# The first shift and scale products: all on the matrix engine in four column tiles, in place of three quarters on VectorE

## The chip, the core and the metric

The kernel runs on one NeuronCore of a Trainium2 chip, as one launch. The metric is the device time of one execution in microseconds (us), from start to end on that core. Smaller is better. Beside the timed runs there is one execution that was recorded by the hardware profiler; its span (first to last instruction) is given with it, and all rows shown below come from that one execution. The engines are called PE (TensorE: matmuls; PEld is its loading of weights), DVE (VectorE), ACT (ScalarE), POOL (GpSimd) and SP (SyncE, which here only issues transfers).

## What is computed

A transformer-like trunk of depth 1 on 256 rows of width 2048, in float32. Ahead of each of its two halves, and at the end, the normalised rows are modulated: `h * (1 + scale) + shift`, where shift, scale and the gates are slices of one product of a conditioning vector with a large matrix. Cut to what matters here:

```python
c_act = jax.nn.silu(c)                               # (1, 2048)
mod = c_act @ w_ada[l] + b_ada[l]                    # (1, 6 * 2048)
sh1, sc1, gt1, sh2, sc2, gt2 = jnp.split(mod, N_MOD, axis=-1)
h = modulate(rms_norm(x, g_mix[l]), sh1, sc1)        # needs sh1, sc1
proj = h @ w_in[l] + b_in[l]                         # the first big product
...                                                  # attention, retention, w_out, conv GLU
fmod = c_act @ w_final_ada + b_final_ada
```

The change is about `sh1` and `sc1` alone: 4096 columns of `w_ada`, 2048 deep, 33.6 MB. Nothing of the first big product can start before part of them is known.

## The kernel before

All products with the 2048-wide activations run on PE. Each weight tile is loaded by SP into `raw` as float32, rounded by ACT into `whi` (`hi`), and the rest is put by DVE into `wlo` (`lo`); `columns` and `tokens` then multiply in three passes (lines 1168 to 1170). A step is one such 128 by 1024 weight tile; a step of `columns` is 24 matmuls of 256 columns.

The modulation vectors are made in 16 **jobs** of 1024 output columns. Jobs 0 to 3 are `sh1` and `sc1`: job j has 512 columns of the shift and the 512 matching ones of the scale, which is what four of the 16 depth tiles k of the first big product need. A job is cut into 16 **units** k of 512 KB (`load_unit`, issued by POOL, line 406), each 128 partitions by 1024 numbers; unit k of the job is the weight's rows `16 p + k`, to be multiplied by `c_act[:, k]`. For jobs 0 to 3 the units go round a ring of eight slots: four in `ada_raw` and four in `arena`. POOL, in order, issues the load of a slot when its former unit has been used.

In jobs 0 to 3 a unit is used in one of two ways. Unit 0, 4, 8 and 12 go to PE (`ada_unit`, line 1220): two matmuls with the one column `c_act[:, k:k+1]` as weights and 512 columns each, into one row of PSUM banks 5 and 6. The twelve others go to DVE (`ada`, line 750): `acc += unit * c_act[:, k]`, one instruction over 128 by 1024. When all are in, `pe_row` (line 766) adds PE's row to row 0 of `acc`, where the bias already stands, and `sum_columns` (line 1203) sums `acc` over its partitions by eight matmuls with `ones`, which also turns the result into columns. `mod_cols` (784, 786) puts it into `mod_col`, ACT modulates four tiles k (`modulate`, 481 and 484), DVE makes their low parts (`h_lo`, 795), and four steps of `columns` run. So the stage is a cycle, once for each of the four jobs. In PE's order one cycle is: `sum_columns(job)`, one `ada_unit` of the next job, then four steps with an `ada_unit` of the next job after each of the first three. In DVE's order the twelve rows of the next job are spread between the low parts.

SP loads the first six chunks (1 MB, two steps each) of `w_in`, one each time that a fourth slot has landed; the next chunk, with the key and value weights, waits until the last unit of job 3 is in (`sp.wait_ge(ada_in[7], 16 * 2 * JOB_SH2)`), and with it come the last four steps and the rest of the kernel. POOL goes on with job 4 (`four_units`) behind job 3.

Of the kernel before, what the change touches and what calls it, by code (L numbers as in the profile page):

```python
# [62 lines left out]
def build(nc, x, c, w_ada, b_ada, g_mix, w_in, b_in, sinks, w_out, g_ffn, w_up, w_conv, b_conv,  # L63
          w_down, w_final_ada, b_final_ada, g_final, rot, decay, masks, eye, out):
    ctx = ExitStack()
    with ctx:
# [19 lines left out]
        c_act = sb("c_act", [P, KT])  # L86
        g_col = sb("g_col", [P, 2, KT])
# [59 lines left out]
        ada_pe = sem("ada_pe")  # L147
        ada_red = sem("ada_red")
# [78 lines left out]
        def rows_before(job):  # L227

            return 13 * job if type(job) is int and job < JOB_SH2 else KT * job - 3 * JOB_SH2
# [19 lines left out]
        def mod_parts(job):  # L249

            if job < JOB_SH2:
                return [(1, 4 * job, 4, 0), (0, 4 * job, 4, 4)]
            return [(3 if job < JOB_SC2 else 2, 8 * (job % 2), 8, 0)]
# [113 lines left out]
        def _(pool):  # L367
# [12 lines left out]
            def start_acc(job):  # L380
# [9 lines left out]
                if job < JOB_SH2:  # L390
                    src = b_ada[0:1, 0:2 * D].rearrange("a (s n) -> a s n", s=2)[:, :, col:col + 512]
                    pool.dma_start(a[0:1, :].rearrange("a (s n) -> a s n", s=2), src).then_inc(bias_in, 16)
# [15 lines left out]
            def eight_units(job, turn):  # L408

                for i in range(2 * RING):  # L410

                    if i % RING == 0 and (job or turn):
                        pool.wait_ge(ada_pe, turn * 2 + (RING * job + i // RING - 1))
                    elif job or turn:
                        pool.wait_ge(ada_acc, turn * 7 + (rows_before(job) - 6 + i - 1 - i // RING))
                    load_unit(job, turn * 8 + i, i)

            def four_units(job, turn):

                for i in range(RING):  # L420
                    if job == JOB_SH2 and type(turn) is int:

                        pool.wait_ge(*((ada_acc, rows_before(3) + 6 + i) if i else (ada_pe, 4 * RING - 1)))
# [4 lines left out]

            start_acc(0)
            nc.gpsimd.memset(ones[:, :], 1.0).then_inc(ones_ready, 1)  # L430

            def next_acc(job):

                pool.wait_ge(bias_in, 16 * (job + 1))
# [22 lines left out]
        def _(act):  # L457
# [36 lines left out]
            nc.scalar.activation(c_act[:, :], c_act[:, :], ACT.Silu).then_inc(cact_ready, 1)  # L494
            act.wait_ge(x_in, 32)
# [233 lines left out]
        def _(dve):  # L729
# [22 lines left out]
            def ada(job, k):  # L752
                if k == 0:
                    dve.wait_ge(bias_in, 16 * (job + 1))
                dve.wait_ge(ada_in[ada_slot(job, k)], ada_value(job, k))
                before = rows_before(job) + (k - 1 - k // RING if job < JOB_SH2 else k)
                if before:
                    dve.wait_ge(ada_acc, before)
                ada_row(acc[:, acc_of(job), :], ada_of_slot(ada_slot(job, k)), c_act[:, k:k + 1])

            def pe_row(job):

                dve.wait_ge(ada_pe, RING * (job + 1))
                dve.wait_ge(ada_acc, rows_before(job) + 12)
                a = acc[0:1, acc_of(job), :].rearrange("p (b n) -> p b n", b=2)
                nc.vector.tensor_tensor(a, a, ps[0:1, 5:7, :], ALU.add).then_inc(ada_acc, 1)

            def ada_turn(job, buf, turn, i):

                if i == 0:  # L770
                    dve.wait_ge(bias_in, job * 16 + 16)
# [4 lines left out]
            def mod_cols(job, bank, col0):  # L776
# [3 lines left out]
                for kind, k, count, col in parts:  # L780
                    src = ps[:, bank, col0 + col:col0 + col + count]
# [22 lines left out]
            dve.wait_ge(cact_ready, 1)  # L804
            for k in (1, 2, 3):
                ada(0, k)
            dve.wait_ge(ssq_ready, 2)
            rstd_of(rstd[:, 0:2], ssq[:, 0:2], D)
            ada(0, 5)
# [3 lines left out]
            for b, k in ((1, 6), (3, 7), (5, 9), (7, 10)):  # L813
                ada(0, k)
# [3 lines left out]
            ada(0, 11)  # L818
            ada(0, 13)

# [5 lines left out]
            ada(0, 14)  # L826
            ada(0, 15)
            pe_row(0)
            dve.wait_ge(cols_ready, 4)

            for job in range(4):
                nxt = [k for k in range(KT) if k % RING] if job < 3 else []
                for k in nxt[:1]:
                    ada(job + 1, k)
# [4 lines left out]
                for i in range(4):  # L839
# [6 lines left out]
                    for k in nxt[1 + 2 * i:3 + 2 * i]:  # L846
                        ada(job + 1, k)
# [669 lines left out]
```

## Time and profile before

| | us |
|---|---|
| median of 3 runs (1274.79 to 1275.76) | 1274.95 |
| the profiled execution, first to last instruction | 1273.8 |
| jobs 0 to 3 and the first steps, up to PE's restart with the key weights | 128.7 |
| PE busy in the span | 1213.5 |
| DVE busy in the span | 936.9 |
| ACT busy in the span | 590.4 |
| moved by transfers, over the span | 343.02 MB |

The profile's page gives the busy time of each engine, the chain of waits that ended last, and the costliest groups of instructions. Behind it stand views of the trace: the timeline (start, duration, engine, line, operation, and in brackets how long the engine sat idle before and what ended that), busy times, granted clock and transfers of chosen stretches, and the chain of waits in order of time. The time of the runs lies 1.15 us above the span. PE is busy nearly all of the time after 133 us, and is not before it, so that the first 130 us are a stage with limits of its own.

### The profile page before, as it was taken

The numbers are of one execution on the slowest core, as the hardware profiler recorded it, in microseconds if no ns is written. First come the engines' busy times: TensorE is split into PE (matmuls) and PEld (weight loads), VectorE is DVE, ScalarE is ACT, GpSimd is POOL, SyncE is SP. The second block draws the span as 40 slices with busy tenths as digits, with TensorE's granted clock in tenths as the row PEclk, the third lists the DMA queues.
The fourth block names the chain that finished last, engine by engine and source line by source line (L and its number), as shares of the span: only waits on it lengthen the run. The fifth ranks groups of instructions, "written<-read, shape, count | busy, mean of one in ns | idle before, by whom it ended". The sixth has DMA issues, their size and how long they took to land.

```text
span 1273.8 us, 22235 instructions
## 1 busy us (share of the span) xinstructions
PE 1213.5 (95%) x7871; PEld 1081.0 (85%) x7871; DVE 936.9 (74%) x1106; ACT 590.4 (46%) x848; POOL 173.1 (14%) x293
## 2 busy tenths in 40 slices
PE   4877999999999998999999999999999999999995
PEld 2555989987888787999999999999999987887884
DVE  5786778789688895467777767777655575778886
ACT  3231636354335445644544445445454455545442
POOL 5543111111121120000100101000000001010000
PEclk8897999999899997999999999999999999999998
DMA  9999988788698994577878787877555456887851
GB/s 360 375 391 330 339 300 285 249 305 308 257 339 304 340 359 161 167 258 272 282 264 287 261 284 263 281 268 277 188 175 193 170 198 249 286 295 253 321 214 66
DMA packets 117092, 343.02 MB, mean 269 GB/s; under 512 B 9670, under 2 KB 12200, under 8 KB 116400
## 3 DMA queue, kind: packets, MB, share of 16 engines
q1 hardware_dynamic: 79232, 206.19, 46.7%
q0 software_dynamic: 37376, 134.30, 28.8%
q10 hardware_dynamic: 432, 1.84, 0.4%
q8 instruction: 32, 0.52, 0.2%
q14 instruction: 20, 0.16, 0.0%
HBM read 340.20 MB, written 2.10 MB: 269 GB/s over the span
## 4 chain that ended last, share of the span: by engine, by line
PE 85%; DVE 6%; DMA 5%; ACT 2%; issue 2%; POOL 1%; POOLq 0%; ACTq 0%; DVEq 0%
PE ps L1168 27%; PE ps L1170 26%; PE ps L1169 26%; DMA ada_raw<-in_w_ada 3%; DVE acc L750 2%; DMA arena<-in_w_ada 1%; DVE wlo L740 1%; PE ps L1211 1%; PE ps L1292 1%; DMA raw<-in_w_in 1%; PE ps L1304 0%; DVE xb L1020 0%; DVE arena L1018 0%; PE ps L1329 0%; PE ps L1220 0%
## 5 line engine op out<-in xcount | busy, mean ns | idle before, releaser
L1168 PE MATMUL ps<-hhi,whi 128*128 128x256 f32 x1824 | 523.7, 287 | 13.3 <-DVE wlo L740 10.4
L1169 PE MATMUL ps<-hlo,whi 128*128 128x256 f32 x1824 | 518.9, 284 | 0.0
L1170 PE MATMUL ps<-hhi,wlo 128*128 128x256 f32 x1824 | 518.8, 284 | 0.0
L470 ACT ACTIVATE whi<-raw 128x1024 fp32r<-128x1024 f32 x248 | 262.6, 1059 | 346.6 <-PE ps L1170 345.1
L745 DVE TENSOR_TENSOR wlo<-raw,whi 128x1024 fp32r<-128x1024 f32 x248 | 303.0, 1222 | 134.1 <-ACT whi L470 132.1
L1168 PEld LDWEIGHTS ps<-hhi,whi 128*128 128x128 f32 x1824 | 353.9, 194 | 32.4 <-issue 26.6
L1169 PEld LDWEIGHTS ps<-hlo,whi 128*128 128x128 f32 x1824 | 354.1, 194 | 0.0
L1170 PEld LDWEIGHTS ps<-hhi,wlo 128*128 128x128 f32 x1824 | 353.9, 194 | 0.0
L750 DVE SCALAR_TENSOR_TENSOR acc<-ada_raw,c_act,acc 128x1024 f32<-128x1024 f32 (+1 forms) x216 | 276.2, 1279 | 24.5 <-DMA ada_raw<-in_w_ada 20.6
L1168 PE MATMUL ps<-whi,hhi 128*128 128x512 f32 x608 | 242.4, 399 | 1.7 <-ACT arena L531 1.0
L1170 PE MATMUL ps<-whi,hlo 128*128 128x512 f32 x608 | 237.7, 391 | 0.0
L1169 PE MATMUL ps<-wlo,hhi 128*128 128x512 f32 x608 | 237.6, 391 | 0.0
L463 ACT ACTIVATE whi<-raw 128x1024 fp32r<-128x1024 f32 x132 | 138.5, 1059 | 197.2 <-PE ps L1170 125.7
L740 DVE TENSOR_TENSOR wlo<-raw,whi 128x1024 fp32r<-128x1024 f32 x132 | 160.5, 1220 | 57.3 <-ACT whi L463 56.8
L406 POOL DMA_DIRECT2D ada_raw<-in_w_ada x160 | 91.0, 569 | 535.3 <-DVE acc L750 504.9
L1168 PEld LDWEIGHTS ps<-whi,hhi 128*128 128x128 f32 x608 | 114.9, 189 | 27.4 <-issue 1.8
L1169 PEld LDWEIGHTS ps<-wlo,hhi 128*128 128x128 f32 x608 | 114.8, 189 | 24.4 <-issue 1.2
L1170 PEld LDWEIGHTS ps<-whi,hlo 128*128 128x128 f32 x608 | 114.7, 189 | 24.3
L1100 DVE TENSOR_TENSOR hlo<-arena,hhi 128x256 fp32r<-128x256 f32 x88 | 37.3, 424 | 61.0 <-ACT hhi L701 60.8
L406 POOL DMA_DIRECT2D ada_raw<-in_w_final_ada x64 | 33.9, 530 | 317.3 <-DVE acc L750 316.6
L1068 DVE SCALAR_TENSOR_TENSOR arena<-ps,conv_col,arena (+1 forms) x88 | 41.9, 479 | 7.3 <-DVE arena L1068 7.1
L388 POOL MEMSET acc<- 128x1024 f32 x16 | 15.5, 968 | 174.8 <-PE ps L1211 167.4
(130 smaller groups left out, 637.5 us busy)
## 6 DMA issues: line engine op xcount, KB each, us to landing
raw<-in_w_up SPq DMA_DIRECT2D x176, 512.0 KB, 4.4
ada_raw<-in_w_ada POOLq DMA_DIRECT2D x160, 512.0 KB, 6.1
raw<-in_w_down SPq DMA_DIRECT2D x44, 1024.0 KB, 6.7
raw<-in_w_in SPq DMA_DIRECT2D x40, 1024.0 KB, 7.4
ada_raw<-in_w_final_ada POOLq DMA_DIRECT2D x64, 512.0 KB, 5.8
arena<-in_w_ada POOLq DMA_DIRECT2D x32, 512.0 KB, 9.6
raw<-in_w_out SPq DMA_DIRECT2D x16, 1024.0 KB, 7.7
xb<-in_x SPq DMA_DIRECT2D x2, 1024.0 KB, 6.2
```

The source lines that it names most:

```text
L388: nc.gpsimd.memset(a, 0.0).then_inc(acc_zero, 1)
L406: pool.dma_start(dst, src).then_inc(ada_in[slot], 16)
L463: nc.scalar.activation(whi[:, step % RING, :], raw_of(step), ACT.Copy).then_inc(hi_ready, 1)
L470: nc.scalar.activation(whi[:, i % RING, :], raw_of(step0 + i), ACT.Copy).then_inc(hi_ready, 1)
L740: nc.vector.tensor_tensor(wlo[:, step % RING, :], raw_of(step), whi[:, step % RING, :], ALU.subtract).then_inc(lo_ready, 1)
L745: nc.vector.tensor_tensor(wlo[:, i % RING, :], raw_of(step0 + i), whi[:, i % RING, :], ALU.subtract).then_inc(lo_ready, 1)
L750: nc.vector.scalar_tensor_tensor(a, w, c_col, a, ALU.mult, ALU.add).then_inc(ada_acc, 1)
L1068: nc.vector.scalar_tensor_tensor(slot(d), bank(d), conv_col[:, bass.ds(tile + (2 - d) * FT, 1)], slot(d), ALU.mult, ALU.add).then_inc(glu_ ...
L1100: nc.vector.tensor_tensor(hlo[:, i, :], actT[:, bass.ds(tile * S, S)], hhi[:, i, :], ALU.subtract).then_inc(hlo_ready, 1)
L1168: nc.tensor.matmul(out_ap, lhs[0], rhs[0], start=start, stop=False, skip_group_check=skip)
L1169: nc.tensor.matmul(out_ap, lhs[0], rhs[1], start=False, stop=False, skip_group_check=skip)
L1170: return nc.tensor.matmul(out_ap, lhs[1], rhs[0], start=False, stop=True, skip_group_check=skip)
```

## The change

Units of jobs 0 to 3 are no longer used by DVE. All 16 go to PE, two at a time: `ada_pair(job, n)` takes units 2n and 2n+1 and issues four matmuls of 512 columns whose weights are 32 columns wide (`c_pad[:, k, :]`: the wanted column and 31 of zeros) and whose outputs stand in partitions 0, 32, 64 and 96 of one PSUM bank (5 or 6, by the job's parity): four column tiles of the array. `pe_rows` adds the bank to the `acc` tile (now zeros with the bias in rows 0 and 32), 128 by 512; `sum_columns` of these jobs has four matmuls with `pick` (two columns of zeros and ones) in place of eight with `ones`. POOL frees slots two by two, by `ada_pe` alone. It also fills `c_pad` and `pick`, and loads the bias by two transfers in place of one, ahead of the first unit's load. `mod_cols` reads the columns of shift and scale from alternating places.

```diff
@@ POOL
-                    if i % RING == 0 and (job or turn):
-                        pool.wait_ge(ada_pe, turn * 2 + (RING * job + i // RING - 1))
-                    elif job or turn:
-                        pool.wait_ge(ada_acc, turn * 7 + (rows_before(job) - 6 + i - 1 - i // RING))
+                    if i % 2 == 0 and (job or turn):
+                        pool.wait_ge(ada_pe, turn * RING + (PAIRS * job - RING + i // 2 + 1))
                     load_unit(job, turn * 8 + i, i)
...
+            nc.gpsimd.memset(c_pad[:, :, :], 0.0).then_inc(pad_zero, 1)
             start_acc(0)
             nc.gpsimd.memset(ones[:, :], 1.0).then_inc(ones_ready, 1)
+            nc.gpsimd.memset(pick[:, :], 0.0).then_inc(ones_ready, 1)
+            pool.wait_ge(ones_ready, 2)
+            for j in range(4):
+                nc.gpsimd.memset(pick[32 * j:32 * (j + 1), j % 2:j % 2 + 1], 1.0).then_inc(ones_ready, 1)
+            pool.wait_ge(ones_ready, 6)
@@ ACT
+            nc.scalar.activation(c_pad[:, :, 0], c_act[:, :], ACT.Copy).then_inc(cact_ready, 1)
@@ DVE
+            def pe_rows(job):
+
+                dve.wait_ge(bias_in, bias_value(job))
+                dve.wait_ge(ada_pe, PAIRS * (job + 1))
+                a = acc[:, acc_of(job), 0:512]
+                nc.vector.tensor_tensor(a, ps[:, 5 + job % 2, :], a, ALU.add).then_inc(ada_acc, 1)
...
-                    for k in nxt[1 + 2 * i:3 + 2 * i]:
-                        ada(job + 1, k)
-                for k in nxt[9:]:
-                    ada(job + 1, k)
                 if job < 3:
-                    pe_row(job + 1)
+                    pe_rows(job + 1)
@@ PE
-                for i in range(8):
+                for i in range(4 if job < JOB_SH2 else 0):
+                    last = nc.tensor.matmul(ps[:, bank, col0 + 2 * i:col0 + 2 * i + 2],
+                                            acc[:, acc_of(job), i * P:(i + 1) * P], pick[:, :], start=True, stop=True)
+                for i in range(0 if job < JOB_SH2 else 8):
...
+            def ada_pair(job, n):
+
+                for j in range(2):
+                    k = 2 * n + j
+                    slot = ada_slot(job, k)
+                    pe.wait_ge(ada_in[slot], ada_value(job, k))
+                    for b in range(2):
+                        row = 32 * (2 * j + b)
+                        last = nc.tensor.matmul(ps[row:row + 32, 5 + job % 2, :], c_pad[:, k, :],
+                                                ada_of_slot(slot)[:, b * 512:(b + 1) * 512],
+                                                start=n == 0, stop=True, skip_group_check=True)
                 last.then_inc(ada_pe, 1)
...
-            ada_unit(0, 0)
-            ada_unit(0, 1)
+            for n in range(4):
+                ada_pair(0, n)
...
-            ada_unit(0, 2)
-            ada_unit(0, 3)
+            for n in range(4, 8):
+                ada_pair(0, n)
...
                 sum_columns(job, 7, 8 * job)
-                if job < 3:
-                    ada_unit(job + 1, 0)
...
                     columns(AQ_STEPS[k] % RING, k, k == 0, lambda b: ps[:, b, :])
-                    if job < 3 and i < 3:
-                        ada_unit(job + 1, i + 1)
+                    if job < 3:
+                        ada_pair(job + 1, 2 * i)
+                        ada_pair(job + 1, 2 * i + 1)
```

PE's order around the sum of job 0, before; L1220 is `ada_unit`, L1203 `sum_columns`, L1168 and L1169 the start of the first step:

```order
L1246 MATMUL ps<-ident,arena 128x8 x2
L1220 MATMUL ps<-ada_raw,c_act 1x512 x2
L1220 MATMUL ps<-arena,c_act 1x512 x2
L1203 MATMUL ps<-ones,acc 128x1 x8
L1220 MATMUL ps<-ada_raw,c_act 1x512 x2
L1168 MATMUL ps<-hhi,whi 128x256
L1169 MATMUL ps<-hlo,whi 128x256
```

The same place after; L1224 is `ada_pair`, L1202 `sum_columns`, L1167 and L1168 the start of the first step:

```order
L1251 MATMUL ps<-ident,arena 128x8 x2
L1224 MATMUL ps<-ada_raw,c_pad 32x512 x8
L1224 MATMUL ps<-arena,c_pad 32x512 x8
L1202 MATMUL ps<-pick,acc 128x2 x4
L1167 MATMUL ps<-hhi,whi 128x256
L1168 MATMUL ps<-hlo,whi 128x256
```

Between the sum and the first step there stood a unit of the next job, and there stands nothing now; the next job's first units come behind the step.

PE's order behind the first step of job 0, before:

```order
L1169 MATMUL ps<-hlo,whi 128x256
L1170 MATMUL ps<-hhi,wlo 128x256
L1220 MATMUL ps<-arena,c_act 1x512 x2
L1168 MATMUL ps<-hhi,whi 128x256
L1169 MATMUL ps<-hlo,whi 128x256
```

And after:

```order
L1168 MATMUL ps<-hlo,whi 128x256
L1169 MATMUL ps<-hhi,wlo 128x256
L1224 MATMUL ps<-ada_raw,c_pad 32x512 x8
L1167 MATMUL ps<-hhi,whi 128x256
L1168 MATMUL ps<-hlo,whi 128x256
```

Two matmuls (one unit) have become eight (two pairs, four units), and so behind each of a job's four steps.

DVE's order from the end of job 0's rows to its first low part of weights, before; L750 is `ada`, L766 `pe_row`, L784 and L786 `mod_cols`, L795 `h_lo`, L740 `lo`:

```order
L750 SCALAR_TENSOR_TENSOR acc<-arena,c_act,acc 128x1024 [waits ada_acc,ada_in7]
L766 TENSOR_TENSOR acc<-acc,ps 1x1024 [waits ada_acc,ada_pe]
L750 SCALAR_TENSOR_TENSOR acc<-ada_raw,c_act,acc 128x1024 [waits ada_acc,ada_in1,cols_ready]
L784 COPY mod_col<-ps 128x4 [waits ada_red]
L786 SCALAR_TENSOR_TENSOR mod_col<-ps,g_col 128x4 [waits dve_link]
L795 TENSOR_TENSOR hlo<-arena,hhi 128x256 [waits hhi_ready] x2
L740 TENSOR_TENSOR wlo<-raw,whi 128x1024 [waits hi_ready]
L750 SCALAR_TENSOR_TENSOR acc<-ada_raw,c_act,acc 128x1024 [waits ada_acc,ada_in2]
```

And after; L781 is `pe_rows`:

```order
L781 TENSOR_TENSOR acc<-ps,acc 128x512 [waits ada_pe,bias_in]
L799 COPY mod_col<-ps 128x4 [waits ada_red,cols_ready]
L801 SCALAR_TENSOR_TENSOR mod_col<-ps,g_col 128x4 [waits dve_link]
L810 TENSOR_TENSOR hlo<-arena,hhi 128x256 [waits hhi_ready] x2
L757 TENSOR_TENSOR wlo<-raw,whi 128x1024 [waits hi_ready]
L810 TENSOR_TENSOR hlo<-arena,hhi 128x256 [waits hhi_ready]
```

The rows of `acc` are gone from between them, the one that stood ahead of `mod_cols` and waited for a unit of the next job included.

## Rows read from the trace of the kernel before

**Rows 1.** Page, part 1: busy us, share of the span, instructions.

```profile
PE 1213.5 (95%) x7871; PEld 1081.0 (85%) x7871; DVE 936.9 (74%) x1106; ACT 590.4 (46%) x848; POOL 173.1 (14%) x293
```

**Rows 2.** Stretches: length; busy PE, PEld, DVE, ACT, POOL; granted clock, DMA share, GB/s.

```profile
30.00:40.00 10.00, 7.88 (x24) 3.31 (x22) 6.19 (x10) 3.50 (x4) 5.77 (x8) 0.73 0.93 342
60.00:70.00 10.00, 7.08 (x45) 5.03 (x44) 6.58 (x7) 2.32 (x3) 3.63 (x6) 0.94 1.03 393
100.00:110.00 10.00, 9.78 (x46) 7.69 (x47) 9.69 (x11) 0.36 (x1) 3.28 (x6) 0.68 0.71 258
110.00:120.00 10.00, 10.00 (x61) 6.62 (x60) 8.98 (x8) 0.00 (x0) 6.47 (x10) 1.00 0.97 341
```

**Rows 3.** Chain that ended last, around the stage's end: start, us, what.

```profile
110.67 7.02 DMA arena<-in_w_ada
117.71 8.50 DMA raw<-in_w_in
...
128.69 0.55 PE ps L1168
```

**Rows 4.** Timeline, starts of job sums on PE: start, us, idle before.

```profile
66.68 1.92 PE L1203 MATMUL ps<-ones,acc 128*128 128x1 f32 x16 [2.92 <-DVE acc L766]
...
120.60 1.92 PE L1203 MATMUL ps<-ones,acc 128*128 128x1 f32 x16
```

**Rows 5.** Timeline of DVE and PE, from job 0's last unit to step 1.

```profile
23.39 0.69 DVE L816 COPY arena<-ps 128x512 f32<-128x512 f32 x1 [0.93 <-PE ps L1237]
...
35.06 1.28 DVE L750 SCALAR_TENSOR_TENSOR acc<-arena,c_act,acc 128x1024 f32<-128x1024 f32 x1 [0.93 <-DMA arena<-in_w_ada]
...
41.03 3.57 PE L1220 MATMUL ps<-ada_raw,c_act 128*1 128x512 f32 x4
41.14 0.16 DVE L784 COPY mod_col<-ps 128x4 f32<-128x4 f32 x1
...
45.26 0.36 PE L1168 MATMUL ps<-hhi,whi 128*128 128x256 f32 x1 [0.65 <-DVE wlo L740]
...
48.29 1.88 PE L1220 MATMUL ps<-arena,c_act 128*1 128x512 f32 x4
50.09 0.39 PE L1168 MATMUL ps<-hhi,whi 128*128 128x256 f32 x1
```

**Rows 6.** Stretches with PE's clock low or PE idle; columns as in rows 2.

```profile
96.20:106.30 10.10, 8.10 (x28) 5.41 (x27) 8.23 (x11) 3.74 (x8) 2.90 (x4) 0.50 0.97 352
...
122.90:128.60 5.70, 0.00 (x0) 0.00 (x0) 1.28 (x2) 1.06 (x1) 0.00 (x0) 0.54 1.08 376
128.70:133.20 4.50, 4.50 (x21) 4.50 (x22) 2.35 (x5) 4.25 (x8) 0.00 (x0) 0.50 1.03 380
```

**Rows 7.** Chain that ended last, the first step of job 2 and its unit.

```profile
100.22 0.55 PE ps L1168
...
105.68 2.17 PE ps L1220 x4
```

**Rows 8.** Timeline of PE, attention scores: one head alone, then parts of two.

```profile
161.65 0.92 PE L1292 MATMUL ps<-arena 64*128 64x128 f32 x4
...
255.49 0.93 PE L1292 MATMUL ps<-arena 64*128 64x256 f32 x6
```

**Rows 9.** The six of them by line: durations ns, first and last start, forms.

```profile
L1292 PE MATMUL ps<-arena x6: 272/376/480, 255.5 to 256.0; 64*128 64x256 f32 x4, 64*128 64x128 f32 x2
```

**Rows 10.** By line: `ada_unit`'s loading of weights (min/median/max ns).

```profile
L1220 PEld LDWEIGHTS ps<-ada_raw,c_act x32: 79/82/128, 10.1 to 111.7; 128*1 128x1 f32 x32
```

**Rows 11.** Timeline of POOL and ACT at the start.

```profile
0.87 0.95 POOL L388 MEMSET acc<- 128x1024 f32 x1 [0.29 <-POOLq L1507]
...
2.91 2.95 POOL L406 DMA_DIRECT2D ada_raw<-in_w_ada  x4
...
8.78 1.91 ACT L500 ACTIVATE arena<-xb 128x2048 f32<-128x2048 f32 x1 [2.48 <-DMA xb<-in_x]
```

**Rows 12.** Timeline of POOL: the last four loads of job 3.

```profile
108.51 2.88 POOL L406 DMA_DIRECT2D arena<-in_w_ada  x4 [3.50 <-PE ps L1220]
```

More of the change, by code:

```diff
@@ L86, in build @@
         c_act = sb("c_act", [P, KT])
+        c_pad = sb("c_pad", [P, KT, 32])
+        pick = sb("pick", [P, 2])
         g_col = sb("g_col", [P, 2, KT])
@@ L147, in build @@
         ada_pe = sem("ada_pe")
+        pad_zero = sem("pad_zero")
         ada_red = sem("ada_red")
@@ L227, in rows_before, with bias_value @@
         def rows_before(job):
-            return 13 * job if type(job) is int and job < JOB_SH2 else KT * job - 3 * JOB_SH2
+            return job if type(job) is int and job < JOB_SH2 else KT * job - 15 * JOB_SH2
+        def bias_value(job):
+            return 32 * (job + 1) if type(job) is int and job < JOB_SH2 else 16 * job + 16 * (JOB_SH2 + 1)
+        PAIRS = KT // 2
         def ada_slot(job, k):
@@ L779, in mod_cols @@
                 parts = mod_parts(job)
-                for kind, k, count, col in parts:
-                    src = ps[:, bank, col0 + col:col0 + col + count]
+                for kind, k, count, cols in parts:
+                    src = ps[:, bank, col0:col0 + 8][:, cols]
                     dst = mod_col[:, kind, k:k + count]
@@ L812, in _ @@
                 nc.vector.tensor_scalar(xn1[:, t, :], xb[:, t, :], rstd[:, t:t + 1], None, ALU.mult).then_inc(xn_ready, 1)
-            for b, k in ((1, 6), (3, 7), (5, 9), (7, 10)):
-                ada(0, k)
+            dve.wait_ge(cact_ready, 2)
+            for b in (1, 3, 5, 7):
                 dve.wait_ge(xt_ps, b + 1)
@@ L825, in _ @@
                 nc.vector.tensor_copy(dst, ps[:, 4, col:col + count]).then_inc(cols_ready, 1)
-            ada(0, 14)
-            ada(0, 15)
-            pe_row(0)
+            pe_rows(0)
             dve.wait_ge(cols_ready, 4)
             for job in range(4):
-                nxt = [k for k in range(KT) if k % RING] if job < 3 else []
-                for k in nxt[:1]:
-                    ada(job + 1, k)
                 if job == 3:
@@ L1212, in sum_rows @@
                                      start=True, stop=True).then_inc(done, 1)
-            def ada_unit(job, turn):
-                k = turn * RING
-                slot = ada_slot(job, k)
-                pe.wait_ge(ada_in[slot], ada_value(job, k))
-                for b in range(2):
-                    last = nc.tensor.matmul(ps[0:1, 5 + b, :], c_act[:, k:k + 1], ada_of_slot(slot)[:, b * 512:(b + 1) * 512],
-                                            start=turn == 0, stop=True, skip_group_check=True)
+            def ada_pair(job, n):
+                for j in range(2):
+                    k = 2 * n + j
[6 more added lines that the diff above has]
+                                                start=n == 0, stop=True, skip_group_check=True)
                 last.then_inc(ada_pe, 1)
-            pe.wait_ge(cact_ready, 1)
-            ada_unit(0, 0)
-            ada_unit(0, 1)
+            pe.wait_ge(cact_ready, 2)
+            for n in range(4):
+                ada_pair(0, n)
             pe.wait_ge(rows_in, 16 * 9)
```

36 lines of the change are left out of this document (12 added, 24 removed).

## The prediction

> **What bounds the kernel now.** I read the page first: PE is busy 95% of the span [rows 1], so whatever delays PE's dense part delays the end. The change touches only jobs 0 to 3, so I then asked for the stage's own limit, in the table of stretches. Where the transfers run full, as in the row at 60 us (share 1.03, 393 GB/s), PE and DVE are both idle for a third of the time: DVE looks crowded in other stretches, but it is not the limit. The transfers are short of full in the three other rows, at 342, 258 and 341 GB/s [rows 2]. Against 391 that is (49 + 133 + 50) x 10 / 391 = 5.9 us of lost transfer time, and this is all that a faster use of the units can win back.
>
> The end of the stage is in the chain of waits: the last unit's load, issued at 110.67, lands 7.02 us later (117.7); SP then loads the key weights, which are there 8.50 us later; PE starts again at 128.69 [rows 3], 11.0 us behind the last unit. From there on PE does not stop. So the time follows **the landing of the last unit**, one to one.
>
> A cycle of one job took (120.60 - 66.68) / 2 = 27.0 us [rows 4]. The transfers alone need as much: 16 units of 512 KB and two chunks of 1024 KB are 10.49 MB, at 391 GB/s 26.8 us. The cycle therefore stands at the transfers' limit, and the change can hardly shorten it; the question is whether it lengthens it.
>
> **What is removed.** 48 rows of `acc` on DVE, 1.28 us each [rows 5], 61 us of work; also the row of the next job ahead of `mod_cols`. On the path to the end they count for little, since the transfers hide them. Their waits held POOL up only briefly. I take nothing for it beyond the 5.9 us above.
>
> **What is added at the start.** POOL has to fill `c_pad` and `pick` and to issue a second bias load before the first unit's load, which stood at 2.91, 2.04 us after the first memset; the added pieces are of the same kinds, so 0 to 2.1 us. Its cover is the load of x, which landed at 8.78 [rows 11] and gets the transfers to itself meanwhile. I take 0.5, because two transfers of 1 MB alone may not fill all engines. ACT's copy into `c_pad` lies in its wait for x. PE now takes units 0 to 7 ahead of the transposes of x, not two of them; its second half begins about when it did, since DVE, without rows of `acc`, copies the transposes out sooner. I cost this at nothing; without that cover it is the 0.69 us of such a copy [rows 5].
>
> **What a cycle costs PE now.** Every use of a unit is now on PE, in PE's order, so a cycle is a sum along PE:
>
> - The job's sum and what follows. `pe_rows`, 128 by 512 out of PSUM: 0.7, by the copy of that size [rows 5]. `sum_columns`: half of 1.92 [rows 4], 1.0. Hops 0.3. From `mod_cols` at 41.14 to the first step at 45.26: 4.1 [rows 5]. Together 6.1 us, in which PE has only the 1.0.
> - Four steps, from 45.26 to 48.29 each [rows 5]: 4 x 3.03 = 12.1.
> - The clock. In job 0 the step ran at full speed, behind a unit that kept PE at work for 3.57 us next to `mod_cols` [rows 5]. That unit is no longer there. What PE does after a pause, the other rows show: at 100.22 a step began and took 5.46 us [rows 7], in a stretch granted 0.50 (1.2 GHz) until 106.3, six us after PE had resumed; and again, after 5.7 us of idling, 0.50 for 4.5 us [rows 6]. With 5 us nearly empty in each cycle I expect the first step at 1.2 GHz each time: 5.46 - 3.03 = 2.4. Bounds: 0, as in job 0, and 3.0, half of the six us.
> - Four times two pairs. One unit took 48.29 to 50.09, 1.80 us: its two float32 matmuls are four records, 0.43 apart, and 0.09 [rows 5]. Two pairs are 16 records. One behind the other: 16 x 0.43 + 0.1 = 6.95. Four side by side: 4 x 0.43 + 0.1 = **1.8**.
>
> No column tiles run side by side in this trace, but row tiles do: one head's two scores (768 columns of records, one half of the rows) took 0.92 us, and three scores of two heads (1280 columns, both halves, [rows 9]) took 0.93 [rows 8]. At 0.43 us per 512 columns the 1280 in line would have taken 0.43 longer than the 768. They ran fully side by side, so I stand near the lower end. I add 0.4, as four first weight loads at 0.08 to 0.13 us [rows 10] may stand bare: d = 2.2.
>
> So a cycle is 6.1 + 12.1 + 2.4 + 4 x 2.2 = **29.4 us**, above the transfers' 27.0. PE has become the limit, by a little.
>
> **The sum.** Job 0's last unit landed at 35.06 [rows 5]; its pair at 1.2 GHz, two rounds of 0.85, ends at 36.8. Three cycles later, at 125.0, job 3's last pair ends. The slot of the last unit is free when half of that job's pairs are used: two steps and two sets of pairs earlier, 2 x (3.03 + 2.2) = 10.5, at 114.5. From there to its landing: POOL restarted at 108.51 with four loads [rows 12], the last landed 9.2 us later [rows 3]; two loads alone, by the bytes, 9.2 - 2 x 1.34 = 6.5. Here two of the four go out a pair earlier: I take 7. It lands at 121.5, against 117.7: +3.8, and with the start +4.3 us. The profiled span is 1273.8 and the runs' median 1.15 above it; set on the median, 1274.95 + 4.3 = **1279.3 us**. The sum moves by 10 us for each us of d (12 in three cycles less 2 in the last half): d of 1.8 gives 1275.3, and 2.5 gives 1282.3. The clock's bounds, three cycles of -2.4 or +0.6, give 1272.1 or 1281.1.
>
> The Trainium skill, "TensorE: Matmul & The Clock Gate", Part 3 (packing small matmuls), gives 3.07 times for four row tiles and 2.38 for three column tiles; by 3.07 d would be an estimated 2.3 and the sum 1280.3. No run here shows four column tiles yet.
>
> **Rivals.**
>
> *The transfers stay full (ends on the other side).* If PE keeps 2.4 GHz through the first step, the cycle is 27.0 and d at 1.8 makes it 25.4; from 27.0 downwards the transfers decide again. The ring of eight slots holds 8 x 1.34 + 2.7 = 13.4 us of transfers, the first pair of the next job frees its slots 6.1 + 3.03 + 1.1 = 10.2 us after the last, so nothing runs dry, and the lost 5.9 us come back: 1269.1 at best, 1270.5 likely. For it: the 61 us off DVE, and that job 0's step did run fast. Against: PE's pause in each cycle, which was filled before.
>
> *The tiles overlap by one record only.* A tile's second record waits for its first; if that holds up the records queued behind it, each starts with the second of the tile before, and two pairs take nine rounds: 9 x 0.43 + 0.1 = 3.95. The cycle is 36.4, half a job 14.0, and the last unit lands at 36.8 + 109.2 - 14.0 + 7 = 139.0: +21.3 and 0.5, **1296.8**. Against it: in that order the six scores would have taken 0.21 us longer than they did.
>
> The same part of the Trainium skill's page has matmuls start and end strictly in program order; by that rule this rival is what happens. The rows on the scores disagree with it for row tiles.
>
> *No overlap: the change doesn't do what it says.* Column tiles need each their own stream of data, where row tiles share one; d = 6.95, the cycle 48.4, and job 0's units alone, eight in line behind the transposes, put its end at about 47. Job 3's last pair ends at 47 + 145 = 192, PE restarts about 194 in place of 128.7: +65, **1340**.
>
> **How the numbers follow.** My forecast 0.62, the transfers full 0.17, overlap by one record 0.14, no overlap 0.07. The range of 8 in 10 leaves out the last and the outer part of the first rival and of the second: 1270.5 to 1297. The forecast's own range, by d, the clock and the load's 6.5 to 9.2, is 1275 to 1284. About 0.2% of the time, 2.55 us, is what a measurement can tell from none, so the same is 1272.4 to 1277.5. Of the forecast's 0.62 a third lies in it (0.20), the rest is slower (0.42); of the full transfers 0.15 is faster and 0.02 the same; the two others are slower. Faster 0.15, same 0.22, slower 0.63.
>
> **What the profile after would show.** Right: sums of jobs 0 to 3 about 29 us apart; eight matmuls of a pair within about 1 us at full clock; the first step of each job at 0.50; gaps in the transfers in the first step of each job; the last unit in at about 121 and PE's restart near 132. Wrong: sums 27 us apart with transfers full throughout (first rival), pairs of 1.9 us (second) or 3.5 us (third). What would make the forecast wrong beside these is a loss at the start: the first unit landing more than 2 us later than at 10.1.

## The result, and the profile after

The changed kernel takes 1287.65 us (median of 4 runs, 1286.91 to 1290.68) beside 1275.36 for the kernel before (median of 4). The ratio given with the runs is 1.0108, 95% interval 1.0086 to 1.013; it is not the quotient of the two medians, which is 1.0096, and in the runs below the two also differ by up to 0.16%. Timed again, beside further runs of the kernel before, it came to 1.0104 (1.0086 to 1.0121). The forecast was 1279.3, so slower was right and the size was not: +12.3 us against +4.35.

The profiled execution of the changed kernel took 1290.68 us, the longest of the four, with a span of 1289.0; in the second profile (below, `e12_changed_again`) the span is 1286.1. On the page, PE's busy time is what it was [rows 1], in a longer span:

```profile
PE 1215.5 (94%) x8031; PEld 1080.1 (84%) x8031; DVE 875.1 (68%) x1058; ACT 590.5 (46%) x849; POOL 174.7 (14%) x303
```

DVE lost the 61 us that were expected, and nothing came of it. The stretches answer to [rows 2]: length; busy PE, PEld, DVE, ACT, POOL; granted clock, DMA share, GB/s.

```profile
40.00:50.00 10.00, 5.77 (x32) 5.57 (x36) 6.39 (x10) 4.74 (x10) 0.28 (x1) 0.54 0.90 345
50.00:60.00 10.00, 10.00 (x84) 6.69 (x80) 0.00 (x0) 2.12 (x2) 6.33 (x9) 1.00 0.64 225
...
80.00:90.00 10.00, 10.00 (x75) 7.30 (x74) 2.51 (x3) 2.12 (x2) 2.82 (x4) 0.84 0.43 152
90.00:100.00 10.00, 10.00 (x80) 6.67 (x74) 0.00 (x0) 0.00 (x0) 5.66 (x8) 1.00 0.97 364
...
110.00:120.00 10.00, 8.57 (x49) 6.71 (x50) 5.36 (x7) 1.50 (x4) 1.16 (x2) 0.63 0.24 91
120.00:130.00 10.00, 10.00 (x84) 6.96 (x83) 0.00 (x0) 0.00 (x0) 7.63 (x13) 1.00 0.97 343
```

Measured as in the prediction against 391 GB/s, these six stretches lose (46 + 166 + 239 + 27 + 300 + 48) x 10 / 391 = 21.1 us of transfers. Before it was 5.9. The difference, 15.2 us, is nearly the whole of the later restart: PE resumes behind the stage at 144.43 instead of 128.69 [rows 3], 15.7 us later. The transfers stop once in each cycle. The job sums (timeline of PE; start, us, what) answer to [rows 4]:

```profile
38.90 1.84 PE L1202 MATMUL ps<-pick,acc 128*128 128x2 f32 x8 [0.95 <-DVE acc L781]
72.59 1.84 PE L1202 MATMUL ps<-pick,acc 128*128 128x2 f32 x8 [0.95 <-DVE acc L781]
102.71 1.02 PE L1202 MATMUL ps<-pick,acc 128*128 128x2 f32 x8 [0.96 <-DVE acc L781]
135.47 1.02 PE L1202 MATMUL ps<-pick,acc 128*128 128x2 f32 x8 [0.95 <-DVE acc L781]
```

(135.47 - 38.90) / 3 = 32.2 us a cycle, against 27.0 before and 29.4 forecast. The column tiles themselves did what was hoped. Two pairs, timeline of PE:

```profile
49.83 1.92 PE L1224 MATMUL ps<-ada_raw,c_pad 128*32 128x512 f32 x16
51.68 0.39 PE L1167 MATMUL ps<-hhi,whi 128*128 128x256 f32 x1
```

Sixteen records, 49.83 to the next step at 51.68: 1.85 us, close to the 1.8 of four rounds.

The chain of waits (start, us, what) shows how a cycle is held, here from job 2's first pairs to the restart:

```profile
87.56 7.72 DMA ada_raw<-in_w_ada
95.29 10.49 DMA raw<-in_w_in
...
106.77 1.04 ACT whi L477
107.81 0.50 ACT arena L495
...
111.43 0.55 PE ps L1167
...
116.89 2.11 PE ps L1224 x16
...
125.88 7.54 DMA arena<-in_w_ada
133.44 8.51 DMA raw<-in_w_in
...
144.43 0.55 PE ps L1167
```

POOL's load of the fourth slot lands at 95.29; only then does SP issue the job's second weight chunk, which lands at 105.78; ACT makes `hi` of it ahead of `modulate`, in its own order; so the first step begins at 111.43, and only the pair behind it frees a slot for POOL. It is a loop: **late pair, late unit, late chunk, late step, late pair**. From the restart on these two profiles hardly differ: 1289.0 - 144.43 = 1144.6 us, before 1273.8 - 128.69 = 1145.1. In the profiles of the runs below this rest is between 1141 and 1146 us, in no order that follows the kernels, and why is open. A difference of some 4 us between two spans therefore says nothing of the stage; the restart and the medians do.

### The profile page after: what moved, and what is told of

It is laid out like the page before. It is cut to its first block, busy times and chain, and to the rows that moved or that the text cites. A ratio compares the mean times of both kernels' runs of the same rounds, so it can differ in the third digit from the quotient of the medians.

```text
span 1289.0 us, 22449 instructions
## 1 busy us (share of the span) xinstructions
PE 1215.5 (94%) x8031; PEld 1080.1 (84%) x8031; DVE 875.1 (68%) x1058; ACT 590.5 (46%) x849; POOL 174.7 (14%) x303
## 3 DMA queue, kind: packets, MB, share of 16 engines
q10 hardware_dynamic: 432, 1.84, 0.4%
## 4 chain that ended last, share of the span: by engine, by line
PE 81%; DMA 7%; DVE 5%; issue 3%; ACT 2%; POOL 1%; POOLq 0%; ACTq 0%; DVEq 0%
PE ps L1167 26%; PE ps L1169 25%; PE ps L1168 25%; DMA arena<-in_w_ada 3%; DMA ada_raw<-in_w_ada 2%; DVE acc L767 2%; DMA raw<-in_w_in 1%; DVE wlo L757 1%; PE ps L1224 1%; PE ps L1213 1%; PE ps L1296 1%; DMA acc<-in_b_ada 1%; PE ps L1308 0%; DVE xb L1019 0%; DVE arena L1017 0%
## 5 line engine op out<-in xcount | busy, mean ns | idle before, releaser
L1167 PE MATMUL ps<-hhi,whi 128*128 128x256 f32 x1824 | 525.3, 288 | 27.0 <-DVE wlo L757 24.0
L1168 PE MATMUL ps<-hlo,whi 128*128 128x256 f32 x1824 | 520.3, 285 | 0.0
L1169 PE MATMUL ps<-hhi,wlo 128*128 128x256 f32 x1824 | 520.2, 285 | 0.0
L1167 PEld LDWEIGHTS ps<-hhi,whi 128*128 128x128 f32 x1824 | 355.5, 195 | 40.7 <-issue 35.8
L1168 PEld LDWEIGHTS ps<-hlo,whi 128*128 128x128 f32 x1824 | 355.6, 195 | 0.0
L1169 PEld LDWEIGHTS ps<-hhi,wlo 128*128 128x128 f32 x1824 | 355.2, 195 | 0.0
L767 DVE SCALAR_TENSOR_TENSOR acc<-ada_raw,c_act,acc 128x1024 f32<-128x1024 f32 (+1 forms) x192 | 245.9, 1281 | 10.4 <-DMA ada_raw<-in_w_ada 5.0
L1167 PE MATMUL ps<-whi,hhi 128*128 128x512 f32 x608 | 242.0, 398 | 3.2 <-DVE wlo L757 2.0
L1169 PE MATMUL ps<-whi,hlo 128*128 128x512 f32 x608 | 237.6, 391 | 0.0
L1168 PE MATMUL ps<-wlo,hhi 128*128 128x512 f32 x608 | 237.5, 391 | 0.0
L1167 PEld LDWEIGHTS ps<-whi,hhi 128*128 128x128 f32 x608 | 114.6, 189 | 29.6 <-issue 3.9
L1169 PEld LDWEIGHTS ps<-whi,hlo 128*128 128x128 f32 x608 | 114.6, 188 | 24.4
L1168 PEld LDWEIGHTS ps<-wlo,hhi 128*128 128x128 f32 x608 | 114.5, 188 | 24.1 <-issue 1.2
L781 DVE TENSOR_TENSOR acc<-ps,acc 128x512 f32<-128x512 f32 x4 | 2.8, 692 | 70.9 <-PE ps L1224 70.9
```

What stands on the lines that cost most here:

```text
L767: nc.vector.scalar_tensor_tensor(a, w, c_col, a, ALU.mult, ALU.add).then_inc(ada_acc, 1)
L1167: nc.tensor.matmul(out_ap, lhs[0], rhs[0], start=start, stop=False, skip_group_check=skip)
L1168: nc.tensor.matmul(out_ap, lhs[0], rhs[1], start=False, stop=False, skip_group_check=skip)
L1169: return nc.tensor.matmul(out_ap, lhs[1], rhs[0], start=False, stop=True, skip_group_check=skip)
```

## The experiments

Two theories were set against each other. R: the ring of slots runs dry, since the next job's first pairs were put *behind the first step*, where the kernel before had a unit ahead of it. S: PE's sum of work, with all the units on it, is too long. A third, C, takes the clock of the first step alone. The ratios that follow are to the kernel before, on the same chip.

**The first pairs ahead of the step.**

```
                 sum_columns(job, 7, 8 * job)
+                if job < 3:
+                    ada_pair(job + 1, 0)
+                    ada_pair(job + 1, 1)
...
-                    if job < 3:
-                        ada_pair(job + 1, 2 * i)
-                        ada_pair(job + 1, 2 * i + 1)
+                    if job < 3 and i < 3:
+                        ada_pair(job + 1, 2 * i + 2)
+                        ada_pair(job + 1, 2 * i + 3)
```

> The changed kernel, with the first two pairs of the next job put behind sum_columns, ahead of the first step, and the other three sets behind steps 0 to 2; all else as changed. Theory R (the ring runs dry): POOL's slots come free only through pairs, and the next job's first pairs stand behind 6 us of boundary and a first step, so the transfers stop once in each cycle. Then here the sums come 27 to 28 us apart, no stretch of 10 us from 40 to 110 us lies under 330 GB/s, the last unit lands at 113 to 119 and the time is 1271 to 1276. Theory S (the sum along PE limits, 29.4 us and more a cycle, wherever the pairs stand): sums stay 29 to 33 us apart and the time within 3 us of 1287.6. Theory C (only the clock of the first step): the first step falls to 3.1 us since PE has work in its pause, cycles of 30 us, 1280 to 1283.

Measured: 1269.6 us, ratio 0.9969 (0.9952 to 0.9986): 0.3% faster than the kernel before, and just below the low end of what theory R asked for. The sums of jobs 0 to 2, two stretches, the weakest between 40 and 110 us among them, and the last unit:

```profile
37.23 1.02 PE L1202 MATMUL ps<-pick,acc 128*128 128x2 f32 x8 [0.96 <-DVE acc L781]
66.10 0.95 PE L1202 MATMUL ps<-pick,acc 128*128 128x2 f32 x8
93.76 0.95 PE L1202 MATMUL ps<-pick,acc 128*128 128x2 f32 x8
```

```profile
50.00:60.00 10.00, 9.40 (x68) 6.30 (x71) 0.00 (x0) 2.12 (x2) 6.30 (x9) 1.00 1.03 389
...
100.00:110.00 10.00, 10.00 (x84) 6.96 (x83) 2.80 (x4) 0.00 (x0) 6.75 (x11) 1.00 1.00 367
```

```profile
105.79 6.93 DMA arena<-in_w_ada
```

A cycle is 28.3 us from sum to sum (the sum now also waits its turn behind a step), the transfers are full, and the last unit lands at 112.72 where before it was 117.7. Theory S falls: the same work on the same engine, in another order, is 1.4% faster than the changed kernel. R foresaw the fed ring, but the move does a second thing: the pairs give PE work in its pause, and the first steps behind them took 3.1, 4.3 and 3.0 us, where they had taken 4.9, 5.1 and 5.4 in the changed kernel. Two runs below, half the dose and the clock, take the two apart.

**The same move, made backwards on the kernel before.** Here DVE keeps its three quarters of the rows, and PE's one unit in four is moved.

```
                 sum_columns(job, 7, 8 * job)
-                if job < 3:
-                    ada_unit(job + 1, 0)
...
                     columns(AQ_STEPS[k] % RING, k, k == 0, lambda b: ps[:, b, :])
+                    if job < 3 and i == 0:
+                        ada_unit(job + 1, 0)
                     if job < 3 and i < 3:
                         ada_unit(job + 1, i + 1)
```

> The kernel before, with one thing changed: the next job's unit 0, which PE took behind sum_columns, now stands behind the first step, ahead of unit 1. VectorE keeps its rows. Theory R: POOL refills its slots in order and slot 0 is the first, so the whole ring waits for that one unit through the boundary and the first step, whatever VectorE has done: gaps in the transfers in each cycle, 3 to 5 us of it, cycles of 29 to 32 us, and the time goes up by 6 to 12 us, to a ratio of 1.005 to 1.009. The rival (it was the use of all units by PE, its clock and its sum, that made the changed kernel slow): one unit in sixteen moved is worth at most 1 us a cycle, a ratio within 0.9985 to 1.002.

Measured: 1289.0 us, ratio 1.0133 (1.0109 to 1.0157), more than theory R asked for and as slow as the changed kernel. Its first two sums, and its stretches:

```profile
37.68 2.33 PE L1203 MATMUL ps<-ones,acc 128*128 128x1 f32 x16 [3.81 <-DVE acc L766]
71.38 1.92 PE L1203 MATMUL ps<-ones,acc 128*128 128x1 f32 x16 [2.84 <-DVE acc L766]
```

```profile
50.00:60.00 10.00, 10.00 (x52) 5.67 (x51) 5.32 (x6) 2.11 (x2) 7.30 (x11) 1.00 0.62 199
80.00:90.00 10.00, 10.00 (x50) 6.93 (x49) 7.34 (x8) 1.06 (x1) 3.87 (x6) 0.83 0.41 150
110.00:120.00 10.00, 8.20 (x31) 5.78 (x32) 9.70 (x11) 1.88 (x5) 0.10 (x1) 0.62 0.31 115
```

A cycle of 33.7 us with the changed kernel's gaps, on the old engine. POOL's own waits say why (engine, line, whom it waited for: us in total, times, longest). Before, with the unit moved, and changed:

```profile
POOL ada_raw L406 <- PE ps L1220: 26.3, 5, 5.9
```

```profile
POOL ada_raw L406 <- PE ps L1220: 52.5, 6, 14.9
```

```profile
POOL ada_raw L416 <- PE ps L1224: 44.9, 6, 14.9
```

POOL takes its slots in order, and slot 0 waits for PE. DVE may have freed the next three: nobody refills them. The four kernels make a square:

| | PE's first use of the next job ahead of the first step | behind it |
|---|---|---|
| DVE three quarters, PE one | 1 (before) | 1.0133 |
| PE alone, column tiles | 0.9969 | 1.0108 and 1.0104 (the change) |

The place costs 1.3 to 1.4% in either row, some 17 us. It acts in both rows in two ways, through the ring and through the clock: the three first steps took 11.5 and 10.4 us together with the use ahead of them, and 15.8 and 15.3 with it behind. Putting all units on PE in column tiles gains 0.3% in the left column, some 4 us; in the right one it reads the same, but there the intervals (1.0109 to 1.0157 and 1.0086 to 1.013) overlap. The change made both at once.

**Half the dose.** Only the next job's first pair ahead of the step:

```
+                if job < 3:
+                    ada_pair(job + 1, 0)
...
-                        ada_pair(job + 1, 2 * i)
                         ada_pair(job + 1, 2 * i + 1)
+                        if i < 3:
+                            ada_pair(job + 1, 2 * i + 2)
```

> The changed kernel, with only the first pair of the next job behind sum_columns; its second pair stays behind the first step, each later set stays two pairs. Half the dose of e1_pairs_first: two slots, 2.7 us of transfers, come free through the boundary and not four. Theory R: gaps of 2 to 3 us in each cycle and a ratio between 1.000 and 1.006. If the mere presence of PE work in the pause (clock) did it, as good as e1_pairs_first, 0.996 to 0.998; if the whole set is needed, 1.008 to 1.011.

Measured: 1280.17 us, ratio 1.0047 (1.0027 to 1.0067). Between the two, as R has it. The gaps are shorter and still there, the longest of them in this stretch:

```profile
100.00:110.00 10.00, 8.13 (x47) 6.48 (x48) 5.63 (x7) 1.95 (x5) 2.13 (x3) 0.63 0.68 256
```

The first steps still took 5.4, 4.5 and 5.4 us, at a granted 0.51, 0.63 and 0.50: 15.3 us together, as in the changed kernel. So the clock gave nothing here, and the 0.6% to the changed kernel, some 7 us, are what the ring alone gives for the one pair.

**The clock.** Nothing but filling matmuls behind the sums:

```
+                if job < 3:
+                    for i in range((5, 5, 9)[job]):
+                        nc.tensor.matmul(ps[:, 4, 0:256], ident[:, :], xb[:, 0, 0:256], start=True, stop=True)
```

> The changed kernel, with 5, 5 and 9 float32 matmuls of 128x256 into a place that nothing reads, behind the sums of jobs 0, 1 and 2: work for PE in its pause, nothing else moved. Theory C (clock): the first steps of jobs 1 to 3, 5.0 to 5.5 us in the changed kernel, fall to 3.1 to 4; at 1.0 to 2.3 us a cycle the time falls by 3 to 7 us, to 1281 to 1284. Theory R: it falls by as much, since the first pairs come earlier by the same, but a gap in the transfers of some 5 us stays in every cycle and the time stays above 1280. If the clock is no term: 1287 to 1288, or later where the filler itself holds up the first step.

Measured: 1280.55 us, ratio 1.0051 (1.0032 to 1.0071), 7 us off the changed kernel's. The stretches of the three first steps, in the changed kernel and then here (the granted clock is the number ahead of the DMA share):

```profile
44.96:49.83 4.87, 4.87 (x25) 4.74 (x25) 3.93 (x5) 0.14 (x1) 0.00 (x0) 0.57 0.80 311
78.58:83.67 5.09, 5.09 (x24) 4.96 (x24) 3.93 (x5) 0.14 (x1) 0.00 (x0) 0.54 0.54 213
111.43:116.81 5.38, 5.38 (x24) 5.16 (x24) 3.93 (x5) 0.14 (x1) 0.00 (x0) 0.50 0.18 66
```

```profile
44.49:49.88 5.39, 5.39 (x24) 5.17 (x24) 3.93 (x5) 0.14 (x1) 0.00 (x0) 0.50 0.82 318
76.14:79.74 3.60, 3.60 (x25) 3.47 (x25) 3.60 (x5) 0.14 (x1) 0.00 (x0) 0.82 1.02 390
105.84:108.87 3.03, 3.03 (x24) 2.90 (x24) 3.03 (x5) 0.14 (x1) 0.00 (x0) 1.00 0.82 306
```

In job 0 the filler ended 4 us ahead of the step and the clock was back at 1.2 GHz; in the other two it paid 1.5 and 2.4 us. So the prediction's clock term is real. The time fell by more than these 3.9 us; that the rest comes through the same loop, since a shorter first step frees the slots earlier, fits the shorter gaps in jobs 1 and 2 (285 GB/s from 80 to 90 us and 281 from 110 to 120, where the changed kernel had 152 and 91), but was not tried by itself. The gap stays all the same: 219 GB/s from 50 to 60 us, and in job 2 even behind a first step at full clock. The time does not tell the theories apart, as C asked for 1281 to 1284 and R for the same fall; what the ring is worth without the clock is shown by the run before, not by this one.

**ACT's order.**

```
-                hi_group(4 * job, 0, 4 if job < 3 else 1)
+                hi_group(4 * job, 0, 2 if job < 3 else 1)
...
+                if job < 3:
+                    hi_group(4 * job, 2, 4)
```

> The changed kernel, with ACT's order changed alone: only the first two of a job's four hi stand ahead of modulate, the other two behind it, so modulate no longer waits for the job's second weight chunk. In the changed kernel's trace job 2's modulate began at 107.72, behind a chunk that landed at 105.78, where job 0 and 1 began 2.3 us behind their sum, so 2.75 us later than it could. If that wait is a term of its own, the first step of job 2 comes 6 us behind the sum, not 8.7, and the time falls by 2 to 3 us, to about 1285. If the ring hides it (the units behind it come no earlier), it stays at 1287 to 1288.

Measured: 1284.18 us, ratio 1.0075 (1.0052 to 1.0099). Job 2's first step does come 5.5 us behind its sum, not 8.7:

```profile
101.53 1.35 PE ps L1204 x8
...
107.02 0.55 PE ps L1169
```

But the time's interval reaches into the changed kernel's (1.0086 upwards), and PE restarts at 140.59, half a microsecond ahead of the changed kernel's second profile. With the chunk out of the chain the next thing in it is the job's last unit, which lands at 99.48. What this wait is worth alone, between nothing and some 8 us, stays open.

**The changed kernel again.**

> The changed kernel as it is, once more, for a second profile of its stage beside kernels on the same chip. PE's restart behind the stage stood at 144.43 in the first profiled execution, which was the longest of its four; in e4_start, with less work at the start, at 140.1. If the first profile was an ordinary one, the restart comes at 143 to 145 again, with modulate of job 2 some 4 us behind its sum; if the place of the clock and of the chunk varies between executions, it comes at 140 to 142. The ratio to before 1.009 to 1.013 either way.

Measured: 1286.43 us, ratio 1.0104. PE restarts at 141.14, so the first profile was one of the late ones. Here the chain goes through the chunk in all three cycles (in the first profile in that of job 2 alone). Two of them, and the last unit:

```profile
54.16 7.35 DMA ada_raw<-in_w_ada
61.53 9.09 DMA raw<-in_w_in
...
71.60 1.04 ACT whi L477
...
76.25 0.55 PE ps L1167
...
81.55 1.04 PE ps L1224 x8
...
85.37 7.50 DMA ada_raw<-in_w_ada
92.89 9.71 DMA raw<-in_w_in
...
121.71 7.69 DMA arena<-in_w_ada
129.41 9.25 DMA raw<-in_w_in
```

61.53 to 92.89 is one round of the loop: 31.4 us.

**What four tiles side by side are worth.** The two units of a pair go one behind the other into two tiles, once in the changed kernel and once with the pairs first:

```
...
-                        row = 32 * (2 * j + b)
+                        row = 32 * b
...
-                                                start=n == 0, stop=True, skip_group_check=True)
+                                                start=n == 0 and j == 0, stop=True, skip_group_check=True)
```

> The changed kernel, with the two units of a pair one behind the other in the same two column tiles (rows 0 and 32) and not side by side in four; pe_rows adds 64 partitions. If column tiles run side by side without limit, two pairs now take 8 rounds of 0.43, 3.5 us, not 1.85. Theory S: every set counts, three cycles of 4 x 1.7 less two sets, 17 us, so 1304 or 1305. Theory R: only the sets ahead of the last released slots count in full; the last sets of a job wait for units anyway (4.7 us in job 1), so 1295 to 1302. If two tiles are no slower than four (the tiles shared something already), 1287 to 1289.

> The kernel of e1_pairs_first, with the two units of a pair one behind the other in two column tiles as in e5_two_tiles: two pairs take 3.63 us and not 1.85. It asks what the four tiles side by side are worth once the ring is fed. Theory R with PE's sum: a cycle is 6.05 of boundary (which holds the first set) + 4 x 3.13 + 3 x 3.63 = 29.5, above the transfers' 27, so PE limits, the last unit lands 3.5 to 5.5 us later than in e1_pairs_first, and the ratio rises from 0.997 to 1.000 to 1.0015. If the transfers still hide it, 0.996 to 0.998.

Measured: 1292.43 us, ratio 1.014 (1.0105 to 1.0175), and 1273.53 us, ratio 0.9999 (0.9985 to 1.0013). Two pairs, in the first of them:

```profile
47.98 3.63 PE L1224 MATMUL ps<-ada_raw,c_pad 128*32 128x512 f32 x16
51.54 0.39 PE L1167 MATMUL ps<-hhi,whi 128*128 128x256 f32 x1
```

3.56 us, nearly twice the 1.85. Twelve sets of pairs are 20 us more work for PE, and the time rises by about 4 us in both orders; in the first the interval still overlaps the changed kernel's. The second came out just below what was expected (1.000 to 1.0015), and its last unit landed 2.3 us later, not 3.5 to 5.5. The first missed both expectations (1304 or 1295 to 1302): PE in the changed kernel was waiting for most of what was added. Its sets of pairs follow one another without a wait, and its cycles of 35.3, 34.3 and 34.2 us are what the prediction's sum along PE gives with d = 3.6, 35.0. So that sum is right *where PE is the limit*; with d = 1.85 it wasn't.

**The start, and the tail.** Four more runs asked about the two ends of the stage. First the fills of `c_pad` and `pick` on DVE instead of POOL; then that together with the pairs first and ACT's order; then, in that kernel, SP's key weights tied to an earlier unit; last, in place of that, POOL holding job 4's first units until the weights have landed. The edits of the last two beside the second:

```
-            sp.wait_ge(ada_in[7], 16 * 2 * JOB_SH2)
+            sp.wait_ge(ada_in[3], 16 * 2 * JOB_SH2)
```

```
+                        if i == 0:
+                            pool.wait_ge(raw_in[raw_slot(14)], raw_value(14))
                         pool.wait_ge(ada_pe, PAIRS * JOB_SH2 - RING + i // 2 + 1)
```

> The changed kernel, with c_pad and pick filled by VectorE, which has nothing to do there, in place of POOL; the second bias load stays on POOL. In the changed kernel's trace the first unit's load stood at 4.83 and landed at 10.97, against 2.91 and 9.99 before. If POOL's start is a term of the time, the load stands at 3.4 to 3.6, the first unit lands at 10.0 to 10.4, and the time falls by 0.5 to 1.0 us. If the x load and the ring hide it (the gaps of the later cycles absorb what is won), it stays the same, within 0.3 us of the changed kernel's ratio to before, 1.0108.

> The changed kernel, with the pairs put first as in e1_pairs_first (ratio to before 0.9969), ACT's order as in e2_act_order and the fills on VectorE as in e4_start. Theory R: with the ring always fed the transfers run full from the first unit on, so an earlier start counts in full: 0.5 to 1 us less than e1_pairs_first, a ratio of 0.996 to 0.9965, and ACT's order is worth nothing here, since no modulate waited for a chunk in that run. If ACT's order still counts, another 1 to 2 us, 0.995.

> The kernel of e6_all, with SP's key weights tied to unit 11 of job 3 (the first load of the last four but one) and not to the last unit: SP issues them some 5 us earlier, ahead of the next job's units, which stood between them and the last unit in the queue. It asks whether the 11 us from the last unit's landing to PE's restart are a fixed tail. If PE's restart follows the key weights, they land 4 to 5 us earlier and the ratio falls from e6_all's by 0.002 to 0.0035. If the last job's sum and modulate hold the restart, it falls by under 0.001, or rises, since the last units now share the transfers with the key weights.

> The kernel of e6_all, with POOL holding job 4's first four units until the weights of steps 14 and 15 have landed. In e6_all and e8_all_keys these units land between job 3's last unit and the key weights, whichever was issued first, 4 x 1.34 us. If the tail from the last unit to PE's restart is this queueing, the key weights land 3 to 6 us earlier, at 115 to 118, PE restarts at 118 to 120.5 and the ratio falls from 0.997 to 0.993 to 0.995. If the key weights' own 8 us (small pieces) or modulate of job 3 hold the restart, it stays at 0.9965 to 0.998; later units of job 4 may also cost VectorE something further on.

Measured, in this order: 1287.24 us, ratio 1.0113 (1.0094 to 1.0133); 1270.42, 0.9973 (0.9961 to 0.9985); 1270.08, 0.9971 (0.996 to 0.9982); 1268.07, 0.9951 (0.9934 to 0.9969). In the first of them the first unit landed at 10.34, 0.6 to 0.9 us earlier than in the changed kernel's two profiles, and nothing measurable came of it in either kernel. The tail, in the chains of the third and the fourth:

```profile
107.38 13.92 DMA raw<-in_w_in
...
123.78 0.55 PE ps L1168
```

```profile
112.44 6.34 DMA raw<-in_w_in
...
121.26 0.55 PE ps L1170
```

Issued 5.1 us earlier, the key weights landed half a microsecond later than in the second kernel (120.79). Held back, job 4's units let them land at 118.78, 6.3 us behind their issue, and PE restarts at 121.26 where the second kernel did at 123.27. So part of the 11 us tail was those units, about 2 us; the expectation of 3 to 6 was too high. This last kernel has the lowest ratio of all, 0.5% ahead of the kernel before. Its interval meets the second kernel's, so the 2 us rest on the chain and not on the times.

## Why the prediction was right, and what was mis-sized

Slower was right. That the time lies within 1270.5 to 1297 is owed to the rivals that this range takes in: the forecast's own range, 1275 to 1284, missed it, and the last unit and the restart came 8 to 12 us behind the 121 and 132 that it named.

**Right: what sets the end.** The time follows the last unit, one to one: it landed at 133.4 instead of 117.7, 15.7 us later; PE's restart came 11.0 us behind it as before, and the span grew by 15.2.

**Right: the tiles.** d was taken as 2.2 with 1.8 as its floor; it was 1.85. The rivals of 3.95 and 6.95 are out: four tiles, each with its own 128 by 512 operand, took the 1.8 us that one was put at.

**Right: the clock.** The first steps ran at a granted 0.57, 0.54 and 0.50, for 4.9 to 5.4 us, where 5.43 was put in the sum.

**Not a term: the start.** The first unit landed 1.0 us later, and taking most of that away changed no time that could be measured.

**Mis-sized: the cycle of 29.4 us and the 7 us from slot to landing.** Here is the prediction's sum beside the two profiles, from the starts and ends of PE's records; each of the first three rows is a total of three cycles.

| us | forecast | first profile | second |
|---|---|---|---|
| job's last pair to the next first step | 18.3 | 23.6 | 23.3 |
| first steps | 16.3 | 15.3 | 15.3 |
| first set of pairs to the end of the last | 53.6 | 57.6 | 55.8 |
| job 0's last pair ends at | 36.8 | 37.9 | 36.2 |
| last unit ahead of the last pair's end | 3.5 | 1.1 | 1.1 |
| last unit lands at | 121.5 | 133.4 | 129.4 |

The first row is some 5 us over: in the first profile the sums of jobs 0 and 1 took 1.84 us at half clock and not 1.0, and `modulate` of job 2 stood behind `hi`, which waited for the late chunk; in the second profile it did so in every job. The third is 2 to 4 us over, though the smaller d alone would have put it 4 us under: pairs waited for units. The fifth is 2.4 short, as the last slot's load took 9.7 us to land and not 7 (second profile: pairs end at 119.74, the unit lands at 129.40). The step that failed is the one that made a cycle "a sum along PE": it took units and weight chunks as there when PE wants them. They weren't, since their loads hang on PE's own first pairs. I had the parts: the ring holds 13.4 us of transfers, and in the forecast's own case the first pair comes 6.1 + 5.4 + 1.1 = 12.6 us behind the last, with the time from issue to landing on top, at least 3.8 us for any of these loads in the trace before: together 16.4. I worked that comparison out only for the rival with full clock, left the landing out of it there too (10.2 + 3.8 is over 13.4 as well, so "nothing runs dry" was wrong), and costed the gap only once, at the end.

**The rival of full transfers** named 1270.5. It is what the tiles give, but in the other order: 0.9969 of 1274.95 is 1271.0. The forecast never asked what the *place* of the pairs costs by itself, though the order of PE's instructions showed it. That place, through the ring and through the clock of the first step, is more than the whole of the loss.

## What to carry to other kernels

When a ring is refilled by one queue in order, ask where in program order the *first* use of a new round stands, not how fast its users are: a single use behind a wait stops the ring for all. A cycle is the longest closed loop (slot, load, what is triggered by its landing, the work that waits for that, slot), so follow each loop round once before an engine's sum is called the cycle. And sum the transfers' lost bytes by stretch: 21.1 us against 5.9 gave the 15.7 us of the later restart to half a microsecond before any cause was known.

## What the hardware showed that was not expected

Four column tiles in float32 run fully side by side: 1.85 us for sixteen records, 3.56 for the same in two tiles, against an estimated 6.95 in line (16 x 0.43 + 0.1), a gain of 3.8 times. In the trace the eight records of a pair stand in two groups of four: the starts within a group lie within 20 ns, and the second group starts 0.45 us behind the first. I read the groups as the first and the second records of the four tiles. The Trainium skill, "TensorE: Matmul & The Clock Gate", Part 3 (packing small matmuls), gives 2.38 times for three column tiles and 3.07 for four row tiles; this case is above both. Its rule that matmuls start and end in program order holds here, by this reading, if a float32 matmul counts as one, and not if each of its two records does, as the rival of 3.95 us read it.

A load issued earlier need not land earlier: the key weights, issued at 107.38, landed at 121.30, behind eight units of POOL's queue, four of which were issued after them. Why they got so small a share is not settled; their rows are the shortest of the weight loads, and that was not tried.
